# A hybrid encoder layer on eight cores: K and V of two heads on arrival, and a reordered pool mixer

## The chip, the cores and the metric

One Trainium2 chip, all 8 cores, each running the same program on its own share of the batch; nothing is exchanged between them. The metric is the device time in microseconds of the slowest core. The granted clock of TensorE is given as a share of its full 2.4 GHz.

## What is computed

One layer. RMSNorm, then one input projection whose columns are a pooling group u (1024), queries, keys and values (1024 each, eight heads of 128). Mixer A takes trailing means of u over windows of 2, 4, 8 and 16 rows on four channel groups, subtracts the token, and applies a linear map per group. Mixer B is differential attention. Both are concatenated into an output projection with a residual; then SwiGLU and a last RMSNorm.

```
u, q, k, v = split(rmsnorm(h, g_mix) @ w_in)
# mixer A, group g, w = (2, 4, 8, 16)[g]
p = mean_of_last_w_rows(u_g) - u_g
a_g = (p @ w_pool[g]) * pool_scale
# mixer B, per head; two maps of half width, mask and relative bias
o = (softmax(q0 k0 + bias) - lam * softmax(q1 k1 + bias)) @ v
b = rmsnorm(o, g_subln) * (1 - lambda_init)
h = h + concat(a, b) @ w_out
h = h + (silu(n @ w_gate) * (n @ w_up)) @ w_down       # n = rmsnorm(h, g_ffn)
```

Outputs are the normalised h, the new rows of k and v, and the last rows of u (pooling state). A core has half of the 128-row query blocks of one prompt (8 blocks), the keys of all 16 blocks, and two decoding streams of 64 rows with 2064 cached keys each: 18 tiles of x in all (16 of the prompt, one of samples, one of 16 meta rows), 1152 query rows.

## The kernel before, in words

Each engine has a program of its own, and semaphores join them. There are four stages.

**Arrival (0 to 179 us on the slowest core).** SP loads the tiles of x (1 MB each) into three buffers (`xs`); a buffer is loaded again once its tile has been squared (ACT, L916) and normalised into `xb` (DVE, L1157). PE transposes the tile (L496), ACT and DVE each evacuate half, and PE multiplies it at once with the K and V columns of NKV = 3 heads (`kv_new`, L510: 16 matmuls of 384 columns for each of the two), then turns the new keys (`k_new_turned`, L522). All of x, transposed, stays in SBUF. For the ten tiles in `STORED`, K and V leave through the buffers `kst` (ACT copy, SP store, POOL cast to bf16). POOL's queue begins with `wk3` and `wv3` (two halves each), the first weight slice, then the round trip of the relative-position table: `r8d` to DRAM, and from there `rscr`, 2176 KB, every head's row repeated for 128 partitions; then slices 1 and 2, and only then the casts. SP's queue begins with six small loads and the gain row `gbc` ahead of the first tile.

**Attention, heads 0 to 7.** Each head is 25 units of scores, exponentials (ACT) and products with V; a unit is 256 keys times 256 queries of a prompt span or a stretch of the cache. A unit near the diagonal also gets a bias from DVE before ACT may run. Between the score step and the V step of a unit PE does filler: the queries of the next head, then, for heads 0 to 4, K and V of head h + 3 out of the x in SBUF; for heads 5, 6 and 7, the pool mixer's blocks (0, 1, 2), (3, 4, 5) and (6, 7). `_order` deals the filler out by nominal cost, and all engines follow the same list.

A mixer block j (128 channels of group j // 2) has these steps: `um`, PE's projection, five pieces (L616); `us`, PE turns the state rows, DVE copies and SP stores them; `pl`, DVE's running sums, log2 of the window plus one steps over 1312 columns (L1229, L1234); and for each group `uo`, six outputs with `w_pool` (L640), which ACT scales into `abT` (L991). The sums of a block are placed after the next block's projection.

**Output projection (from 823.5 us).** `wo` is w_out in four slices of 512 columns. Slice 0 is issued on POOL's queue after the last block's projection, the other three after the last head's output has been turned. The residual `hres` is loaded by SP: four tiles once the last block's projection and the state stores are done, the rest once the last output `uo` is filled.

**SwiGLU and the last norm (to the end).** 11 groups of gate, up and down, weights streamed; not touched.

Weight slices of w_in (128 columns, 1 MB) rotate through three buffers `wsl`; each is issued by `w_issue` once its predecessor has been used.

Of the kernel before, what the change touches and what calls it, by code (L numbers as in the profile page):

```python
# [121 lines left out]
NKV = 3  # L122
# [22 lines left out]
def _mixer(blocks):  # L145
# [17 lines left out]
def _beside(h):  # L163
# [64 lines left out]
def build_program():  # L228
# [61 lines left out]
    NXS = 3  # L290
# [6 lines left out]
    Kb3 = [Kb[:, 3 * i:3 * i + 3, :] for i in range(3)]  # L297
# [12 lines left out]
    wk3 = sb("wk3", [128, 16, 384], BF16)  # L310
    wv3 = sb("wv3", [128, 16, 384], BF16)
# [82 lines left out]
    d_par, d_oh, d_r8d, d_rscr, d_st, d_g = sem("d_par"), sem("d_oh"), sem("d_r8d"), sem("d_rscr"), sem("d_st"), sem("d_g")  # L394
# [56 lines left out]
    for _i in STORED:  # L451
        CASTS += [CASTS[-1] + 1, CASTS[-1] + 3]
# [23 lines left out]
    def pe_program():  # L476
# [22 lines left out]
        def kv_new(n):  # L499
# [4 lines left out]
            for key, w, d_ in (("nk", wk3, d_wk), ("nv", wv3, d_wv)):  # L504
                b, v = take((key, n), ring(8))
                wait_all(v)
                for c in range(16):
                    if n == 0 and c % 8 == 0:
                        pe.wait_ge(d_[c // 8], 16)
                    mm = pe.matmul(bkf(b)[0:R, 0:384], lhsT=src[:, c, :], rhs=w[:, c, :], start=(c == 0), stop=(c == 15))  # L510
                mm.then_inc(full[b], 1)

        def k_new_turned(n):
# [7 lines left out]
            for x in range(3):  # L521
# [98 lines left out]
        def block_state(j):  # L620
            u = ubuf[j % 3]
            pe.wait_ge(s_u, j + 1)
# [251 lines left out]
    def act_program():  # L874
# [23 lines left out]
        def kv_out(n):  # L898
            i, r0_, R = TILES[n]
            if n in STORED:  # L900
                for x, key in enumerate(("nk", "nv")):
# [3 lines left out]
                    act.copy(out=st[0:R, 0:3, :].rearrange("p a b -> p (a b)"), in_=bkf(b)[0:R, 0:384]).then_inc(free[b], 1)  # L905
            else:
                b, nf = use[("nk", n)]
                act.wait_ge(full[b], nf)
                act.copy(out=Kb3[n % 3][0:R, :, :].rearrange("p a b -> p (a b)"), in_=bkf(b)[0:R, 0:384]).then_inc(free[b], 1)
# [58 lines left out]
        def block_out(j, t):  # L968
            u = ubuf[j % 3]
# [103 lines left out]
    def dve_program():  # L1073
# [57 lines left out]
        def v_new_out(n):  # L1131
# [3 lines left out]
            dve.tensor_copy(out=values_pair(i, R), in_=bkf(b)[0:R, 0:256].rearrange("p (a d) -> p a d", d=128))  # L1135
            dve.tensor_copy(out=values_of(2)[0:R, i, 0:128], in_=bkf(b)[0:R, 256:384]).then_inc(free[b], 1)

        def k_new_out(n):
# [4 lines left out]
            src = bkb(b)[:, 0:384].rearrange("p (a r) -> p a r", r=128)  # L1143
            dve.tensor_copy(out=kv01[:, :, c0:c0 + R], in_=src[:, 0:2, 0:R])
            dve.tensor_copy(out=keys_of(2)[:, c0:c0 + R], in_=src[:, 2, 0:R]).then_inc(free[b], 1)
# [64 lines left out]
        def state_out(j):  # L1210
            b, nf = use[("us", j)]
            dve.wait_ge(full[b], nf)
            if j >= 2:
                dve.wait_ge(d_pst[j % 2], 16 * (j // 2))
            dve.tensor_copy(out=pst[j % 2][:, :], in_=bkf(b)[0:16, 0:384]).then_inc(free[b], 1)
            if j == 0:
# [3 lines left out]
        def pooled(j, st):  # L1220

            g, cc = j // 2, j % 2
            u = ubuf[j % 3]
            cur = utmp[(st - 1) % 2] if st else u
            if st == 0 and j:
                dve.wait_ge(s_p, j)
# [3 lines left out]
            else:  # L1230
                if g:
                    b, nf = use[("uo", g - 1, 1, 2)]
# [177 lines left out]
    def pool_program():  # L1410
# [3 lines left out]
        for w, d_, c0 in ((wk3, d_wk, 2048), (wv3, d_wv, 3072)):  # L1414
            for half in range(2):
                pool.dma_start(out=w[:, 8 * half:8 * half + 8, :], in_=w_in_v[:, 8 * half:8 * half + 8, c0:c0 + 384]).then_inc(d_[half], 16)
# [319 lines left out]
```

## Time and profile before

| | |
|---|---|
| median of 3 runs | 2045.62 us (2043.74 to 2198.74) |
| the profiled execution | 2045.16 us |
| its span on core 7, the slowest | 2044.0 us |
| spans of the eight cores | 2018.4 to 2044.0 us |
| PE busy | 1859.6 us, 91% |
| DVE, ACT, POOL busy | 764.7, 472.9, 186.6 us |
| HBM read, written | 257.89 MB, 21.45 MB |

Busy time of PE counts a matmul from its start to a modelled end, so it is no measure of work at full speed; the granted clock stands beside it where it matters. In a row of windows the columns are: the stretch; its length and PE's busy time (with the number of matmuls); PE's weight loads; DVE; ACT; POOL; the granted clock; the DMA engines' busy share; GB/s. In a timeline: start, length, engine and line, operation, tile written and read, shapes, count, and in brackets the idle time before it with what ended it.

### The profile page before, as it was taken

The page shows a single profiled execution, that of the slowest core. Times are in us where ns is not written, and L with a number is a line of the kernel's source. Part 1 is how long each engine was busy: PE and PEld are TensorE (multiplying, and loading weights), DVE is VectorE, ACT ScalarE, POOL GpSimd, SP SyncE. Part 2 cuts the span into 40 slices and gives each one's busy share as a digit, 9 for nine tenths or more (in the row PEclk, how much of TensorE's full clock was granted, in tenths as well). Part 3 has the DMA queues.
Part 4 walks back from the last instruction along what each step waited for, and adds up shares of the span by engine and source line. Part 5 has one row for each costly group of instructions (what it writes and reads, how often), then busy time and mean ns, then how long its engine had stood idle before and what let it go on. Part 6 is the DMA issues. An engine that isn't in the chain of part 4 may idle for free.

```text
span 2044.0 us, 36635 instructions; the slowest of 8 cores (2018.4 to 2044.0 us)
## 1 busy us (share of the span) xinstructions
PE 1859.6 (91%) x14232; PEld 1042.6 (51%) x14232; DVE 764.7 (37%) x1520; ACT 472.9 (23%) x744; POOL 186.6 (9%) x242
## 2 busy tenths in 40 slices
PE   2799899999998875899989999999999999999995
PEld 1465677767754443344445444454545454444542
DVE  3362244344345465234103342515151423324158
ACT  2453344444444444032100000000000000000004
POOL 1102122121111000100100000000000000000000
PEclk9899899999999987899999999999999999999998
DMA  9855765676477426940776264453453553635204
GB/s 200 184 182 72 79 75 57 78 74 67 63 66 73 37 23 144 207 62 21 106 101 83 42 83 71 54 83 57 68 83 42 83 68 57 83 54 72 42 1 185
DMA packets 256991, 167.67 MB, mean 82 GB/s; under 512 B 125473, under 2 KB 245729, under 8 KB 251944
## 3 DMA queue, kind: packets, MB, share of 16 engines
q0 software_dynamic: 231888, 114.06, 45.4%
q1 hardware_dynamic: 24936, 51.26, 7.8%
q8 instruction: 119, 1.95, 0.4%
q14 instruction: 48, 0.39, 0.1%
HBM read 257.89 MB, written 21.45 MB: 137 GB/s over the span
## 4 chain that ended last, share of the span: by engine, by line
PE 78%; DMA 7%; DVE 7%; issue 4%; ACT 3%; POOL 0%; DVEq 0%; SPq 0%; ACTq 0%; POOLq 0%
PE score L844 16%; PE score L847 16%; PE bank L863 16%; PE bank L603 5%; PE bank L616 3%; PE score L818 3%; PE bank L731 3%; PE bank L818 2%; DMA xs<-xin 2%; DMA wgu<-w_up 2%; PE bank L587 2%; PE bank L510 2%; PE score L689 2%; PE bank L758 2%; PE score L510 2%
## 5 line engine op out<-in xcount | busy, mean ns | idle before, releaser
L844 PE MATMUL score<-abT,wgu 128*128 128x512 bf16 (+1 forms) x2112 | 369.0, 328 | 15.3 <-DMA wgu<-w_up 9.0
L847 PE MATMUL score<-abT,wgu 128*128 128x512 bf16 (+1 forms) x2112 | 364.7, 326 | 0.0
L863 PE MATMUL bank<-wd,actT 128*128 128x512 bf16 x1584 | 344.3, 379 | 11.0 <-DVE hres L1392 7.3
L1368 DVE TENSOR_TENSOR actT<-score,sgt 128x512 bf16<-128x512 f32 x132 | 73.7, 558 | 632.8 <-ACT sgt L1046 632.8
L1392 DVE TENSOR_TENSOR hres<-bank,hres 128x512 f32<-128x512 f32 x396 | 271.6, 691 | 69.0 <-PE bank L863 68.4
L844 PEld LDWEIGHTS score<-abT,wgu 128*128 128x128 bf16 x2112 | 179.2, 98 | 191.4 <-issue 22.2
L1046 ACT ACTIVATE sgt<-score 128x512 f32<-128x512 f32 x132 | 64.8, 491 | 915.4 <-PE score L847 915.4
L847 PEld LDWEIGHTS score<-abT,wgu 128*128 128x128 bf16 x2112 | 178.9, 98 | 166.2
L863 PEld LDWEIGHTS bank<-wd,actT 128*128 128x128 bf16 x1584 | 153.9, 98 | 198.2 <-issue 14.8
L960 ACT ACTIVATE pt<-score,cols 128x1024 bf16<-128x1024 f32 x128 | 141.7, 1113 | 219.9 <-PE score L689 113.0
L731 PE MATMUL bank<-kv,pt 128*128 128x129 bf16 x1024 | 80.4, 221 | 28.0 <-ACT pt L960 13.0
L603 PE MATMUL bank<-w,xO 128*128 128x128 bf16 x1280 | 83.3, 221 | 13.2 <-issue 8.5
L1180 DVE TENSOR_TENSOR score<-score,bt 128x512 f32<-128x512 f32 x64 | 43.9, 698 | 136.3 <-PE score L689 100.7
L1537 POOL DMA_DIRECT2D wgu<-w_gate x22 | 25.3, 1148 | 747.4 <-PE score L847 591.7
L731 PEld LDWEIGHTS bank<-kv,pt 128*128 128x128 bf16 x1024 | 64.7, 98 | 45.5 <-issue 38.0
L603 PEld LDWEIGHTS bank<-w,xO 128*128 128x128 bf16 x1280 | 73.4, 99 | 22.5 <-issue 21.9
L818 PE MATMUL score<-wo,abT 128*128 128x512 bf16 x320 | 73.0, 388 | 1.8 <-DVE abT L1255 1.8
L616 PE MATMUL bank<-xO,w 128*128 128x512 bf16 x256 | 63.4, 395 | 2.5 <-DVE kcT L1283 1.6
L818 PE MATMUL bank<-wo,abT 128*128 128x512 bf16 x256 | 57.9, 385 | 2.7 <-DMA wo<-w_out 2.7
L577 PE MATMUL bank<-xO,w 128*128 128x512 bf16 x256 | 60.1, 380 | 0.0
L818 PEld LDWEIGHTS score<-wo,abT 128*128 128x128 bf16 x320 | 31.6, 99 | 40.6 <-issue 5.4
L689 PE MATMUL score<-QT,kv 64*128 64x256 bf16 x512 | 50.6, 276 | 0.8 <-ACT QT L943 0.8
(253 smaller groups left out, 1660.7 us busy)
## 6 DMA issues: line engine op xcount, KB each, us to landing
wgu<-w_gate POOLq DMA_DIRECT2D x22, 1024.0 KB, 10.2
wgu<-w_up POOLq DMA_DIRECT2D x22, 1024.0 KB, 14.4
wd<-w_down POOLq DMA_DIRECT2D x11, 2048.0 KB, 14.5
xs<-xin SPq DMA_DIRECT2D x17, 1024.0 KB, 11.1
w<-w_in POOLq DMA_DIRECT2D x26, 512.0 KB, 9.4
y<-hres SPq DMA_DIRECT2D x9, 1024.0 KB, 3.9
ktm<-ck POOLq DMA_DIRECT2D x16, 512.0 KB, 7.8
vc<-cv POOLq DMA_DIRECT2D x16, 512.0 KB, 11.7
```

Of the source, the lines that this page charges most:

```text
L510: mm = pe.matmul(bkf(b)[0:R, 0:384], lhsT=src[:, c, :], rhs=w[:, c, :], start=(c == 0), stop=(c == 15))
L603: mm = pe.matmul(bkf(b)[:, 128 * t:128 * t + 128], lhsT=src[:, c, c0:c0 + 128], rhs=w[:, c, :], start=(c == 0), stop=(c == 15))
L616: mm = pe.matmul(bkf(b)[:, 0:n], lhsT=wsl[wi % NW][:, c, :], rhs=src[:, c, c0:c0 + n], start=(c == 0), stop=(c == 15))
L689: mm = pe.matmul(area[:, m, 256 * sl:256 * sl + 256], lhsT=kt[rows[m], k0:k0 + 128], rhs=qt[rows[m], 256 * p:256 * p + 256], start=True, s ...
L731: mm = pe.matmul(bkf(4 + q)[:, 129 * m:129 * m + 129], lhsT=pt[:, c0:c0 + 128], rhs=v_[:, 2 * i + sl, 0:129], start=(i == 0 and sl == 0 an ...
L818: mm = pe.matmul(bkf(b), lhsT=abT[:, c, tt * 128:(tt + 1) * 128], rhs=wo[cb][:, c, :], start=(c == 0), stop=(c == 15))
L844: mm = pe.matmul(bkf(bA)[:, 0:n], lhsT=wgu[pair % 2][:, c, 0, sub * 128:(sub + 1) * 128], rhs=n2T[:, c, c0:c0 + n], start=(c == 0), stop=( ...
L847: mm = pe.matmul(bkf(bB)[:, 0:n], lhsT=wgu[pair % 2][:, c, 1, sub * 128:(sub + 1) * 128], rhs=n2T[:, c, c0:c0 + n], start=(c == 0), stop=( ...
L863: mm = pe.matmul(bkf(b), lhsT=actT[g % 2][:, i, tt * 128:(tt + 1) * 128], rhs=wd[g % 2][:, i, cb * 512:(cb + 1) * 512], start=(i == 0), st ...
L960: act.activation(out=pt[:, :, :], in_=area, func=AF.Exp, bias=far, scale=ATT_SCALE).then_inc(s_pt, 1)
L1368: dve.tensor_tensor(out=actT[g % 2][:, i, c0:c0 + n], in0=bkf(b)[:, 0:n], in1=sgt[k[0] % 2][:, 0:n], op=ALU.mult).then_inc(free[b], 1)
L1392: dve.tensor_tensor(out=hv, in0=bkf(b), in1=hv, op=ALU.add).then_inc(free[b], 1)
```

## The change

K and V of only two heads are made on arrival (`NKV` 3 to 2, matmuls of 256 columns). Head 0 to 5 then carry K and V of head h + 2. The pool mixer stands beside heads 6 and 7 alone, four blocks each, in the order 6, 7, 4, 5 and 2, 3, 0, 1, so that the widest windows come first; `TURN[j]` is a block's place in that order. In the start, SP loads the first x tile before all else and the gain row after the second. POOL's table round trip, the first slice and slices 1 and 2 move in among the casts (after the sixth, seventh and ninth stored tile), and the fan-out `rscr` is split: two heads there, six after the first cache loads. Slice 0 of w_out still follows the last block's projection, which is block 1's now, and the residual follows the last steps of the mixer as before.

```diff
-NKV = 3
+NKV = 2
+
+MIX = {6: (6, 7, 4, 5), 7: (2, 3, 0, 1)}
+BLOCKS = MIX[6] + MIX[7]
+TURN = {j: i for i, j in enumerate(BLOCKS)}
+LAST = BLOCKS[-1]
...
     for j in blocks:
         out += main(j) + late
-        late = (result(j // 2 - 1) if j % 2 == 0 and j else []) + sums(j)
+        late = (result(j // 2 + 1) if j % 2 == 0 and j < 6 else []) + sums(j)
     return out, late
...
-    blocks = {5: (0, 1, 2), 6: (3, 4, 5), 7: (6, 7)}
-    late = _mixer(blocks[h - 1])[1] if h > 5 else []
-    main, own = _mixer(blocks[h])
+    late = _mixer(MIX[6])[1] if h == 7 else []
+    main, own = _mixer(MIX[h])
     if h == 7:
 
-        own += [(("pad",), 9000), (("pad",), 9000)] + [(("uo", 3, dc, t), 500) for dc in range(2) for t in range(3)]
+        own += [(("pad",), 6000)] + [(("uo", 0, dc, t), 500) for dc in range(2) for t in range(3)]
         return main[:5] + late + main[5:] + own
...
-            for key, w, d_ in (("nk", wk3, d_wk), ("nv", wv3, d_wv)):
+            for key, w, d_ in (("nk", wk2, d_wk), ("nv", wv2, d_wv)):
...
-                    mm = pe.matmul(bkf(b)[0:R, 0:384], lhsT=src[:, c, :], rhs=w[:, c, :], start=(c == 0), stop=(c == 15))
+                    mm = pe.matmul(bkf(b)[0:R, 0:256], lhsT=src[:, c, :], rhs=w[:, c, :], start=(c == 0), stop=(c == 15))
...
-            for x in range(3):
+            for x in range(2):
                 mm = pe.transpose(bkb(b)[:, 128 * x:128 * x + R], Kb3[n % 3][0:R, x, :], ident_b[0:R, 0:R])
...
         def block_out(j, t):
-            u = ubuf[j % 3]
-            if j >= 3 and t == 0:
-                act.wait_ge(s_p, j - 2)
-                b, nf = use[("us", j - 3)]
+            u = ubuf[TURN[j] % 3]
+            if TURN[j] >= 3 and t == 0:
+                act.wait_ge(s_p, TURN[j] - 2)
+                b, nf = use[("us", BLOCKS[TURN[j] - 3])]
...
-        w_issue(0)
-        for i in range(2):
-            pool.wait_ge(*gone[("r8", i)])
-        pool.dma_start(out=r8d.ap(), in_=r8[:]).then_inc(d_r8d, 16)
-        pool.wait_ge(d_r8d, 16)
-        pool.dma_start(out=rscr.ap(), in_=bass.AP(r8d, 0, [[LTOT, 8], [0, 128], [1, LTOT]])).then_inc(d_rscr, 16)
-
-        pool.wait_ge(*gone["ohc"])
-        w_issue(1)
-        w_issue(2)
...
+            if x == 5:
+                for t in range(2):
+                    pool.wait_ge(*gone[("r8", t)])
+                pool.dma_start(out=r8d.ap(), in_=r8[:]).then_inc(d_r8d, 16)
+                w_issue(0)
+            if x == 6:
+                pool.wait_ge(d_r8d, 16)
+                pool.dma_start(out=rscr.ap()[0:2], in_=bass.AP(r8d, 0, [[LTOT, 2], [0, 128], [1, LTOT]])).then_inc(d_rscr, 16)
+            if x == 8:
+
+                pool.wait_ge(*gone["ohc"])
+                w_issue(1)
+                w_issue(2)
...
+        pool.dma_start(out=rscr.ap()[2:8], in_=bass.AP(r8d, 2 * LTOT, [[LTOT, 6], [0, 128], [1, LTOT]])).then_inc(d_rscr2, 16)
         pool.dma_start(out=wp[:], in_=w_pool.ap().rearrange("g (cc p) d -> p g cc d", p=128)).then_inc(d_wp, 16)
...
     def sp_program():
+        sp.dma_start(out=xs[0][:], in_=xin.ap()[R_SAMP:R_SAMP + 128, :]).then_inc(d_xs[0], 16)
...
-        sp.dma_start(out=gbc[:], in_=gmix.ap().partition_broadcast(128)).then_inc(d_g, 16)
-
...
-        for n in range(NXS):
-            x_load(n)
+
+        x_load(1)
+        sp.dma_start(out=gbc[:], in_=gmix.ap().partition_broadcast(128)).then_inc(d_g, 16)
+        x_load(2)
...
-        b, nf = use[("um", 7, 2)]
+        b, nf = use[("um", LAST, 2)]
         sp.wait_ge(full[b], nf)
         sp.dma_start(out=hres[:, 0:4, :], in_=bass.AP(xin, 128 * D, [[D, 128], [256 * D, 4], [1, D]])).then_inc(d_h[0], 16)
-        b, nf = use[("uo", 3, 1, 2)]
+        b, nf = use[("uo", 0, 1, 2)]
```

## Rows read from the trace of the kernel before

**Rows 1.** Windows of core 7: arrival, a K/V head, heads 5, 6 and 7.

```profile
0.00:60.00 60.00, 20.48 (x129) 12.84 (x130) 16.69 (x37) 17.93 (x25) 6.08 (x12) 0.94 0.98 198
...
103.00:179.00 76.00, 76.00 (x583) 49.85 (x581) 36.81 (x71) 36.51 (x60) 7.17 (x18) 0.97 0.43 135
...
346.40:420.40 74.00, 69.96 (x974) 52.50 (x973) 29.49 (x93) 32.90 (x47) 13.90 (x20) 1.00 0.64 70
...
569.40:642.50 73.10, 66.02 (x634) 39.07 (x635) 34.28 (x93) 34.49 (x54) 11.45 (x13) 0.95 0.73 68
642.50:731.80 89.30, 71.06 (x660) 41.09 (x659) 42.99 (x101) 40.56 (x66) 10.37 (x13) 0.97 0.49 46
731.80:814.50 82.70, 58.38 (x558) 35.70 (x556) 48.62 (x105) 37.72 (x58) 4.48 (x5) 0.85 0.50 91
```

**Rows 2.** Timeline of PE in the arrival, core 7.

```profile
30.94 1.87 PE L496 MATMUL score<-ident_b,xb 128*128 128x128 bf16 x16 [30.94 <-DVE xb L1157]
...
53.27 2.72 PE L510 MATMUL score<-wv,xHS 128*128 128x384 bf16 x8 [6.80 <-DMA wv<-w_in]
...
102.66 1.87 PE L496 MATMUL bank<-ident_b,xb 128*128 128x128 bf16 x16 [7.92 <-DVE xb L1157]
...
156.36 2.76 PE L510 MATMUL bank<-wk,xF 128*128 128x384 bf16 x16
158.96 2.76 PE L510 MATMUL score<-wv,xF 128*128 128x384 bf16 x16
...
162.62 2.76 PE L510 MATMUL bank<-wk,xO 128*128 128x384 bf16 x16
```

**Rows 3.** DMA issues, median us to landing: two from 0 to 60, one from 120.

```profile
xs<-xin SPq DMA_DIRECT2D x6, 1024.0 KB, 12.9
...
gbc<-g_mix SPq DMA_DIRECT2D x1, 1024.0 KB, 17.2
...
xs<-xin SPq DMA_DIRECT2D x4, 1024.0 KB, 6.6
```

**Rows 4.** Timelines of ACT, DVE and POOL in the arrival.

```profile
43.18 1.91 ACT L916 ACTIVATE junk<-xs 128x2048 bf16<-128x2048 f32 x1 [7.68 <-DMA xs<-xin]
...
46.01 2.35 DVE L1157 SCALAR_TENSOR_TENSOR xb<-xs,cols,gbc 128x2048 bf16<-128x2048 f32 x1 [0.17 <-DVE cols L1152]
...
63.71 1.13 POOL L1431 DMA_DIRECT2D rscr<-r8d  x1 [23.61 <-DMA r8d<-r]
```

**Rows 5.** The chain at 192 us (start, length), and a group of head 5.

```profile
192.78 1.73 PE bank L577 x8
...
L616 PE MATMUL bank<-xHS,w 128*128 128x256 bf16 x48 | 5.8, 273 | 0.0
```

**Rows 6.** Groups of head 6, then two of head 7: busy, mean ns, idle before.

```profile
L640 PE MATMUL bank<-pb,wp 128*128 128x512 bf16 (+1 forms) x24 | 5.8, 347 | 6.3 <-ACT abT L991 4.2 <-ACT u L979 2.0
...
L731 PE MATMUL bank<-kv,pt 128*128 128x129 bf16 x128 | 10.3, 225 | 13.1 <-ACT pt L960 9.7 <-DVE wdiff L1205 3.5
...
L1229 DVE TENSOR_TENSOR ut<-ut 128x1310 f32<-128x1310 f32 x3 | 4.6, 1523 | 0.3
```

**Rows 7.** Timelines of POOL, SP and PE and DMA issues, before the projection.

```profile
772.70 1.18 POOL L1499 DMA_DIRECT2D wo<-w_out  x1 [37.59 <-PE bank L616]
...
791.32 0.40 SPq L1650 DMA_DIRECT2D hres<-xin  x1
812.62 0.40 SPq L1653 DMA_DIRECT2D hres<-xin  x1
...
796.45 0.37 PE L738 MATMUL bank<-kv,pt 16*128 16x129 bf16 x2 [2.55 <-ACT pt L963]
...
849.59 8.43 PE L818 MATMUL bank<-wo,abT 128*128 128x512 bf16 x32 [2.75 <-DMA wo<-w_out]
...
hres<-xin SPq DMA_DIRECT2D x2, 4096.0 KB, 17.9
wo<-w_out POOLq DMA_DIRECT2D x1, 2048.0 KB, 18.3
```

More of the change, by code:

```diff
@@ L296, in build_program @@
     Kb = sb("Kb", [128, 10, 128], BF16)
-    Kb3 = [Kb[:, 3 * i:3 * i + 3, :] for i in range(3)]
+    Kb3 = [Kb[:, 2 * i:2 * i + 2, :] for i in range(3)]
     QT = [sb(f"QT{i}", [128, NQ], BF16) for i in range(2)]
@@ L904, in kv_out @@
                     st = staged(2 * STORED.index(n) + x, 1)
-                    act.copy(out=st[0:R, 0:3, :].rearrange("p a b -> p (a b)"), in_=bkf(b)[0:R, 0:384]).then_inc(free[b], 1)
+                    act.copy(out=st[0:R, 0:2, :].rearrange("p a b -> p (a b)"), in_=bkf(b)[0:R, 0:256]).then_inc(free[b], 1)
             else:
@@ L908, in kv_out @@
                 act.wait_ge(full[b], nf)
-                act.copy(out=Kb3[n % 3][0:R, :, :].rearrange("p a b -> p (a b)"), in_=bkf(b)[0:R, 0:384]).then_inc(free[b], 1)
+                act.copy(out=Kb3[n % 3][0:R, :, :].rearrange("p a b -> p (a b)"), in_=bkf(b)[0:R, 0:256]).then_inc(free[b], 1)
         for n in range(NT + 3):
@@ L1134, in v_new_out @@
             dve.wait_ge(full[b], nf)
-            dve.tensor_copy(out=values_pair(i, R), in_=bkf(b)[0:R, 0:256].rearrange("p (a d) -> p a d", d=128))
-            dve.tensor_copy(out=values_of(2)[0:R, i, 0:128], in_=bkf(b)[0:R, 256:384]).then_inc(free[b], 1)
+            dve.tensor_copy(out=values_pair(i, R), in_=bkf(b)[0:R, 0:256].rearrange("p (a d) -> p a d", d=128)).then_inc(free[b], 1)
         def k_new_out(n):
@@ L1142, in k_new_out @@
             dve.wait_ge(full[b], nf)
-            src = bkb(b)[:, 0:384].rearrange("p (a r) -> p a r", r=128)
-            dve.tensor_copy(out=kv01[:, :, c0:c0 + R], in_=src[:, 0:2, 0:R])
-            dve.tensor_copy(out=keys_of(2)[:, c0:c0 + R], in_=src[:, 2, 0:R]).then_inc(free[b], 1)
+            src = bkb(b)[:, 0:256].rearrange("p (a r) -> p a r", r=128)
+            dve.tensor_copy(out=kv01[:, :, c0:c0 + R], in_=src[:, :, 0:R]).then_inc(free[b], 1)
         for n in range(NT + 4):
@@ L1230, in pooled @@
             else:
-                if g:
-                    b, nf = use[("uo", g - 1, 1, 2)]
+                if g < 3:
+                    b, nf = use[("uo", g + 1, 1, 2)]
                     dve.wait_ge(full[b], nf)
@@ L1413, in pool_program @@
         pool.affine_select(out=ident_f[:], in_=ident_f[:], pattern=[[-1, 128]], compare_op=ALU.is_equal, fill=0.0, base=0, channel_multiplier=1).then_inc(s_const, 1)
-        for w, d_, c0 in ((wk3, d_wk, 2048), (wv3, d_wv, 3072)):
+        for w, d_, c0 in ((wk2, d_wk, 2048), (wv2, d_wv, 3072)):
             for half in range(2):
-                pool.dma_start(out=w[:, 8 * half:8 * half + 8, :], in_=w_in_v[:, 8 * half:8 * half + 8, c0:c0 + 384]).then_inc(d_[half], 16)
+                pool.dma_start(out=w[:, 8 * half:8 * half + 8, :], in_=w_in_v[:, 8 * half:8 * half + 8, c0:c0 + 256]).then_inc(d_[half], 16)
         def w_issue(i, after=None):
@@ L1508, in pool_program @@
                     w_issue(SLICE_AT[(kind[0], lab[1])] + NW, lab[:3])
[L1509 removed]
+                    if kind == "um" and lab[1] == LAST:
                         b, nf = use[lab[:3]]
```

39 lines of the change are left out of this document (19 added, 20 removed).

## The prediction

> **What bounds the kernel now.** The profiled execution took 2045.16 us for a span of 2044.0 us on core 7, so about 1 us lies outside the span, and it stands within 0.5 us of the median of the three runs (2045.62). I work on core 7's clock and add the difference to the median. The stretches come first, from the table of windows [rows 1]. From 0 to 179 us the 18 tiles of x arrive: PE is busy for 20 of the first 60 us, while DMA is busy for 98% of them; from 103 to 179 PE never pauses and DMA falls to 43%. So the arrival has two halves: the loads set the first, PE the second. A head that carries K and V of another (346 to 420) takes 74.0 us with PE busy 70.0: PE sets it. The mixer heads are another matter: head 5 takes 73.1 with PE busy 66.0, head 6 89.3 with 71.1, head 7 82.7 with 58.4 at a granted clock of 0.85 of full. In heads 6 and 7 PE stands idle for 18 and 24 us. Everything after 823.5 us is a dense chain of matmuls that the change does not touch, except for the loads that open it.
>
> Next the arrival in order of time [rows 2]. PE waits for the second half of the V weights until 53.3 us, and for a late x tile until 102.7. After that the period is 156.36 to 162.62, 6.26 us a tile: 2.60 for K (16 matmuls of 384 columns, 162.5 ns each), 2.60 for V, and 1.06 of transposes.
>
> **The arrival, part by part.** K and V of two heads are 32 matmuls of 256 columns in place of 384. No row has a 256-column matmul at this place; the mixer's 48 of them took 5.8 us, 121 ns each [rows 5], pipeline ends included; two thirds of 162.5 is 108. So K and V cost 3.5 to 3.9 us, and with 0.9 for x's transposes and 0.11 for two of K the period is 4.5 to 4.9; I take 4.7. The Trainium skill's TensorE: Matmul & The Clock Gate (Part 2, Back-to-back issue gap) gives N/2.4 + 2.5 ns from start to start, which is 109 ns for 256 columns and agrees with the 162.5 ns shown for 384. By the rule alone the period would be 4.5, and 17 tiles would end 3.4 us sooner.
>
> Can the rest keep 4.7? Of a tile ACT has the square, the root, half the evacuation and copies of K and V, DVE the normalisation and the other half: about 4.1 us a tile each by their busy time in the 76 us of PE's half (36.5 and 36.8 us, for the nine tiles still normalised there) [rows 1], before they too lose a third of their K and V copies. That is close under 4.7. The loads: three buffers of x, and a buffer is held from the square's start at 43.2 to the end of the normalisation at 48.4, 5.2 us [rows 4]. A load takes 12.9 us to land in the first 60 us and 6.6 after 120 us, where the queues have thinned out [rows 3]. The loads allow (6.6 + 5.2) / 3 = 3.9 to (12.9 + 5.2) / 3 = 6.0 us a tile. Two things that crowd them leave: the table fan-out of 2176 KB shrinks to two heads' quarter, and three weight slices are issued later. How much engine time they leave no row tells; the bounds of the period hold it.
>
> When does the paced part start? Tile 0 is now first in SP's queue, so it comes well before the 30.9 at which PE first transposed it [rows 2], but normalising waits for the gain row, whose DMA is moved behind two loads and took 17 us before [rows 3]: x0 is transposed at about 25. That is then covered: PE must wait for the V weights anyway. The last of these landed at 53 [rows 2]; they keep their number of packets, with two thirds of the bytes, and nothing shortens their start. I take 47 (bounds 40 and 53). POOL no longer waits 23.6 us for its table round trip in front of the first casts [rows 4], so nothing of PE's stands behind it. Sum: 47 + 2.5 for the first V + 17 x 4.7 = 129.5, say 131 us against 178.7: **minus 48** (minus 40 to minus 56).
>
> Cover that goes: the last two slices are now issued two tiles before the end, 9 us each, just ahead of the cache loads on POOL's queue, and the other six heads' tables go behind these. Queries of head 0 (8 us) and of head 1 cover the slices. I add **2** to head 0 (0 to 8).
>
> **Heads 5 to 7.** Head 5 turns from mixer to K/V head: 74.0 for 73.1, with PE work of 70. One mixer block is 32 matmuls of 512 columns (eight take 1.73 us in the chain of waits) and 16 of 256 columns (121 ns each), 8.8 us [rows 5]; one group's output is 12 matmuls, 2.9 us [rows 6]. Head 6's 71.1 us at a clock of 0.97 are some 69 at full clock, so it lost 20 of its 89; head 5's 66.0 at 0.95 are 63, a loss of 10; head 7's 58.4 at 0.85 are about 51, a loss of 32. Head 6 goes from three blocks and two outputs to four and one: 69 + 8.8 - 2.9 = 75. Head 7 goes from two blocks and two outputs to four and three: 51 + 17.6 + 2.9 = 71.5. So this work must go where PE was idle. What made it idle? DVE's sums: each step over 1312 columns takes 1.5 us [rows 6], a block of width w has log2 w + 1 of them, and behind them in DVE's order stand the bias additions of the next scores. In head 7 two runs of five stand together at the end without filler, and PE waits 9.7 us for probabilities [rows 6]; outputs queue behind ACT's 0.7 us (6.3 us of waits in head 6). I set the new order out from the planner's costs. In head 6 the sums of block 6 come right after the scores of the third span (before the differences that free the output banks: about 4.7 us of stall), those of block 7 just around the last near unit (5.5), block 4's at the end (3.6, as now), six outputs (2.5), and a few as in any K/V head: 19. In head 7 the short sums fall between blocks; 18 outputs cost 9.5, the rest 5.5: 15. So head 6 takes 94 and head 7 86.5. Heads 5 to 7: 74 + 94 + 86.5 = 254.5 against 245.1: **plus 9**. With head 5's loss of 10 in both it were 240.5 (minus 5); with head 6's 20 in both 260.5 (plus 15); these estimated stalls are the least certain part, and I leave 5 more above.
>
> **The opening of the output projection.** The first slice of w_out is issued after the last block, at 772.7, 51 us before its use, and takes 18.3 [rows 7]; now the last block stands ahead of unit 19 of 25. That unit began at 796.5 [rows 7], 27 us before the projection; six more outputs ahead of the end make it about 33. It still lands. But SP's loads of the residual, issued at 791.3 and 812.6, wait for the state stores and the last output: both now go out 10 to 15 us before the projection, 9 MB at 18 us for 4 MB [rows 7]. They share the engines with the second slice, which already came 2.75 us late at 849.6. At equal turns it lands some 32 us after its issue in place of 26: **plus 6** (0 to 20). The Trainium skill's DMA: Bandwidth & Descriptors (Queues, rings and completion order) says that an engine takes turns between queues at packet granularity. The residual's packets are the longer ones, so by that rule the slice would come after nearly all of the residual, near 35 us, and the loss would be 9.
>
> **Sum:** -48 + 2 + 9 + 6 = -31; 2045.6 - 31 = 2014.6, which I give as 2014. Two per cent, about what a measurement of this kernel tells from no change, is 41 us, to 2004.7 or 2086.5.
>
> **Rivals.** (A) The mixer heads absorb the moved work as well as head 5 did, and the projection opens as before: -50 + 2 - 5 + 2 = -51, 1995. For it: PE's idle time of 42 us in two heads, and the widest sums now have blocks behind them. Against it: head 6 already had three blocks of filler and lost 20 us. (B) The projection waits for its loads in earnest: residual and two slices are 17.8 MB of source that used to start 51 us ahead and now start 33 ahead, the bulk at 15. If it drains at the 200 GB/s of the arrival, the second slice is 20 us late, and with head 6 at 100: -48 + 2 + 16 + 20 = -10, 2035. (C) The side on which it gets slower: the loads, not PE, pace the whole arrival. From 30.9 to 102.7 eight tiles came at 9.0 us each [rows 2]. If that holds for all, the last transposes stand at 25 + 17 x 9.0 = 178 and K and V end at 189: +10, with the other terms +27, 2073. It decides at 7.4 us a tile (then -17 for the arrival cancels the 17 of the rest), which needs loads that take 17 us to land; the rows show 12.9 at worst in the median, with the tables still there.
>
> **Chances.** The forecast (2005 to 2025) 0.52, A 0.27, B 0.15, C 0.06. Faster by over 2% is A and a little of the forecast's edge: 0.30. Within 2% 0.65, slower 0.05. With the arrival's term at -56 rival A reaches 1985, with the projection's at +30 rival B 2045. The range leaves out the outer thirds of A and B, and C: 1989 to 2038.
>
> **What would show it.** The arrival's last V matmul near 131 us, with 4.7 us from tile to tile, and a wait for the V weights near 47. K/V heads of 74 us six times over. Head 6 longer than head 7, the waits of PE for ACT's probabilities no longer 9 us in one piece. PE's wait for w_out's second slice about 9 us. I would be wrong if a period of 5.5 or more stands in the arrival (DVE and ACT then bound it), if heads 6 and 7 stay under 170 together, or if the projection waits for the residual.

## The result and the profile after

The changed kernel takes 2058.47 us, the median of six executions; the kernel before, run beside it, takes 2047.73, also of six. The ratio is 1.0053, 95% interval 1.0031 to 1.0075: slower by half a per cent, where 2014 was forecast. That is less than the two per cent that the prediction counts as a change, but it is clear of 1. Some executions run slower as a whole, with a lower granted clock on one or both dies, and all ratios and comparisons here leave them out; of experiment 4 two others remain, so that it has no interval.

The profiled execution took 2058.0 us. Its slowest core is core 4, with a span of 2057.0 us. Core 7, which the prediction goes by, has 2051.4 (2044.0 before).

First the stretches, from the table of windows of core 7 of the changed kernel (columns: stretch, its length, busy time of PE, PE's weight loads, DVE, ACT and GpSimd, granted clock, DMA's share, GB/s). The second stretch is new here; the others answer to [rows 1].

```profile
0.00:60.00 60.00, 25.08 (x207) 19.55 (x208) 22.64 (x44) 24.03 (x36) 7.44 (x14) 0.94 0.83 189
60.00:111.00 51.00, 45.22 (x493) 40.85 (x490) 34.09 (x48) 35.37 (x58) 6.83 (x13) 1.00 0.79 218
103.00:140.50 37.50, 29.99 (x298) 26.82 (x296) 15.30 (x23) 14.39 (x25) 7.60 (x10) 0.91 0.46 106
326.90:400.90 74.00, 69.94 (x975) 52.55 (x973) 29.48 (x93) 32.86 (x47) 13.91 (x20) 1.00 0.59 70
549.70:623.70 74.00, 69.93 (x974) 52.57 (x973) 29.45 (x93) 32.83 (x47) 13.87 (x21) 1.00 0.61 70
623.70:723.60 99.90, 78.72 (x696) 44.87 (x694) 49.80 (x104) 39.34 (x65) 12.54 (x15) 0.95 0.58 56
723.60:818.70 95.10, 78.46 (x670) 44.73 (x668) 49.41 (x107) 44.16 (x74) 5.64 (x6) 0.91 0.41 66
```

The arrival ends at 140.5 instead of 178.9, and PE is no longer busy without pause in its second half. A K/V head takes the same 74.0, head 5 is now one of them, and heads 6 and 7 take 99.9 and 95.1 where they took 89.3 and 82.7.

Next PE's timeline on the same core (start, length, line, output and inputs, count; in brackets the idle time ahead and what ended it). It answers to [rows 2] and to the PE row of [rows 7].

```profile
45.39 1.87 PE L514 MATMUL score<-wv,xHS 128*128 128x256 bf16 x8 [6.23 <-DMA wv<-w_in]
...
101.24 1.05 PE L500 MATMUL bank<-ident_b,xb 128*128 128x128 bf16 x16 [1.29 <-DVE xb L1159]
...
103.88 1.91 PE L514 MATMUL score<-wv,xO 128*128 128x256 bf16 x16
105.62 0.28 PE L526 MATMUL score<-ident_b,Kb 128*128 128x128 bf16 x2
...
111.69 1.05 PE L500 MATMUL score<-ident_b,xb 128*128 128x128 bf16 x16 [1.29 <-DVE xb L1159]
...
122.57 1.86 PE L500 MATMUL bank<-ident_b,xb 128*128 128x128 bf16 x16 [6.22 <-DVE xb L1159]
...
140.54 7.07 PE L581 MATMUL bank<-xO,w 128*128 128x512 bf16 x32
...
167.25 1.01 PE L663 MATMUL bank<-ident_b,ktm 128*128 128x128 bf16 x8 [14.64 <-DMA ktm<-ck]
...
678.45 1.03 PE L735 MATMUL bank<-kv,pt 128*128 128x129 bf16 x8 [7.52 <-DVE wdiff L1207]
...
858.97 1.44 PE L822 MATMUL bank<-wo,abT 128*128 128x512 bf16 x3 [7.95 <-DMA wo<-w_out]
```

Four things are to be seen. Every second tile (those whose K and V are stored) PE waits 1.29 us for the normalised x, so two tiles take 111.69 - 101.24 = 10.45 us, 5.2 each. One tile near the end is 6.2 late. The cache keys of head 0 come 14.6 us late. And w_out's second slice comes 7.95 late, where it came 2.75 late before.

Between the first slice of w_out (794.06) and the others (827.43) SP issues the residual in one lump; in [rows 7] the two loads stood 21 us apart:

```profile
810.26 0.40 SPq L1658 DMA_DIRECT2D hres<-xin  x1
816.81 0.40 SPq L1661 DMA_DIRECT2D hres<-xin  x1
```

Here are core 7's accounts, from the same rows of both timelines. Arrival: -38.4 us. From its end to GpSimd's mask of head 1: 96.7 before, 115.8 after, +19.1. Heads 1 to 5: +0.5. Heads 6 and 7, from GpSimd's mask of head 6 to its issue of the last three slices of w_out: 177.4 to 200.4, +23.0. From there to the first gate matmul: 143.0 to 149.0, +6.0. Sum +10.2, and that matmul starts 10.2 us later (966.24 to 976.39). Behind it this core is 2.8 us shorter, without an edit there.

### The profile page after: what moved, and what is told of

Its sections match the earlier page's. It is cut to its first block, busy times and chain, and to the rows that moved or that the text cites. A ratio compares the mean times of both kernels' runs of the same rounds, so it can differ in the third digit from the quotient of the medians.

```text
span 2057.0 us, 37469 instructions; the slowest of 8 cores (2031.7 to 2057.0 us)
## 1 busy us (share of the span) xinstructions
PE 1854.0 (90%) x14540; PEld 1070.0 (52%) x14704; DVE 764.0 (37%) x1500; ACT 473.8 (23%) x752; POOL 192.2 (9%) x243
## 4 chain that ended last, share of the span: by engine, by line
PE 77%; DMA 8%; DVE 7%; issue 4%; ACT 3%; DVEq 0%; POOL 0%; ACTq 0%; POOLq 0%; SPq 0%
PE score L848 16%; PE score L851 16%; PE bank L867 15%; PE bank L607 6%; PE bank L620 3%; PE bank L735 3%; PE score L822 3%; PE bank L822 2%; DMA wv<-w_in 2%; DMA wgu<-w_up 2%; PE bank L591 2%; PE score L693 2%; DMA wo<-w_out 1%; PE bank L762 1%; DVE hres L1394 1%
## 5 line engine op out<-in xcount | busy, mean ns | idle before, releaser
L851 PEld LDWEIGHTS score<-abT,wgu 128*128 128x128 bf16 x2112 | 178.9, 98 | 166.1
L867 PEld LDWEIGHTS bank<-wd,actT 128*128 128x128 bf16 x1584 | 153.9, 98 | 198.5 <-issue 15.1
L964 ACT ACTIVATE pt<-score,cols 128x1024 bf16<-128x1024 f32 x128 | 142.0, 1114 | 209.4 <-PE score L693 110.7
L607 PE MATMUL bank<-w,xO 128*128 128x128 bf16 x1536 | 98.1, 219 | 5.9 <-ACT kst L940 5.6
L607 PEld LDWEIGHTS bank<-w,xO 128*128 128x128 bf16 x1536 | 86.5, 98 | 16.6 <-issue 15.7
L1426 POOL DMA_DIRECT2D w<-w_in x28 | 32.6, 1165 | 220.0 <-PE bank L620 71.2
## 6 DMA issues: line engine op xcount, KB each, us to landing
wd<-w_down POOLq DMA_DIRECT2D x11, 2048.0 KB, 12.8
vc<-cv POOLq DMA_DIRECT2D x16, 512.0 KB, 12.8
```

What stands on the lines that cost most here:

```text
L607: mm = pe.matmul(bkf(b)[:, 128 * t:128 * t + 128], lhsT=src[:, c, c0:c0 + 128], rhs=w[:, c, :], start=(c == 0), stop=(c == 15))
L851: mm = pe.matmul(bkf(bB)[:, 0:n], lhsT=wgu[pair % 2][:, c, 1, sub * 128:(sub + 1) * 128], rhs=n2T[:, c, c0:c0 + n], start=(c == 0), stop=( ...
L867: mm = pe.matmul(bkf(b), lhsT=actT[g % 2][:, i, tt * 128:(tt + 1) * 128], rhs=wd[g % 2][:, i, cb * 512:(cb + 1) * 512], start=(i == 0), st ...
L964: act.activation(out=pt[:, :, :], in_=area, func=AF.Exp, bias=far, scale=ATT_SCALE).then_inc(s_pt, 1)
```

## The experiments

The kernels are compared by marks in the timelines of one execution each, as means over the eight cores (us from the start). "Mask" is GpSimd's memset in a bias tile: the first of the kernel for head 0, and for the others the one at the head's start, which is for the tile of the next head. "Slices" is GpSimd's issue of w_out's last three slices; "gate" the first gate matmul. The first mask also waits for the bias rows' loads, so it isn't the arrival's end; where that is needed it is given, as the start of the first matmul of the queries. Up to head 1 the changed kernel, 6 and 7 are the same program, and their marks for head 1 differ by 4.6 us between executions (245.7, 241.2, 241.1); a difference of that size there says little by itself.

| kernel | mask of head 0 | of head 1 | of head 6 | slices | gate | heads 6 and 7 | slices to gate |
|---|---|---|---|---|---|---|---|
| before | 191.6 | 271.4 | 641.0 | 818.6 | 959.1 | 177.6 | 140.5 |
| changed | 157.7 | 245.7 | 616.8 | 818.9 | 967.2 | 202.1 | 148.3 |
| 1 narrow blocks first | 158.1 | 243.3 | 614.6 | 813.2 | 953.3 | 198.6 | 140.1 |
| 2 old start | 169.6 | 245.6 | 616.9 | 818.5 | 965.5 | 201.6 | 147.0 |
| 3 start alone, on before | 176.7 | 266.2 | 635.8 | 813.4 | 954.3 | 177.6 | 140.9 |
| 4 = 1 + head 0's loads in order | 151.9 | 230.5 | 601.6 | 800.1 | 940.1 | 198.5 | 140.0 |
| 5 = 3 + head 0's loads in order | 175.3 | 252.1 | 621.0 | 798.5 | 939.2 | 177.5 | 140.7 |
| 6 thin sums, on changed | 155.4 | 241.2 | 612.6 | 798.6 | 946.8 | 186.0 | 148.2 |
| 7 residual early, on changed | 155.3 | 241.1 | 612.3 | 814.5 | 955.4 | 202.2 | 140.9 |
| 8 = 4 + square ahead | 141.5 | 218.7 | 590.3 | 787.8 | 927.4 | 197.6 | 139.5 |
| 9 = 8 + first sums on GpSimd | 142.1 | 218.8 | 590.2 | 787.0 | 926.8 | 196.8 | 139.9 |
| 10 thin sums, on before | 188.7 | 268.0 | 635.0 | 790.3 | 930.0 | 155.2 | 139.8 |
| 11 = 5 + square ahead | 175.4 | 252.9 | 627.1 | 804.4 | 944.2 | 177.3 | 139.8 |

**1. Narrow blocks first.** The old order of blocks in the two heads; the outputs' order follows.

```diff
-MIX = {6: (6, 7, 4, 5), 7: (2, 3, 0, 1)}
+MIX = {6: (0, 1, 2, 3), 7: (4, 5, 6, 7)}
```

> The changed kernel with the mixer's blocks in the old order (0 to 3 beside head 6, 4 to 7 beside head 7). Theory one (the order is what the heads lose by: the widest sums fall on the third span): heads 6 and 7 get 5 to 10 us shorter than the 200 us that they take in the changed kernel. Theory two (the heads lose by the work itself, four blocks a head, and a wide block's sums cost the same wherever they stand): within 5 us of 200, or longer, as the two runs of five sums come back to the end of head 7 with little filler behind them (PE then waits 5 to 9 us in one piece).

Ratio 0.9986 (0.9962 to 1.0010), against 1.0053 for the change. The order costs 3.5 us in heads 6 and 7, less than the 5 that theory one asked for, and 8 in the projection, which neither theory named. So theory two stands for the heads: most of their loss isn't the order's. With narrow blocks first the two residual loads left 24 and 12 us ahead of the slices (core 7: 781.50 and 793.48, slices at 805.44), and PE waited 1.49 for the second slice.

**2. The old start.** The changed kernel with the gain row ahead of x, and the table's trip and three slices ahead of the casts.

> The changed kernel with the start of the kernel before: gain row ahead of the first x tile, table round trip and three weight slices in front of the casts, all eight heads' tables at once. Theory one (the two late slices and the late tables hold back the first cache tile): PE's first cache transposes wait 2 us in place of 12 to 17, the arrival itself ends later by some 8 us (26 to 30 us of other traffic in its loads), so the total stays within 6 us of the changed kernel. Theory two (the cache tile is late because the arrival ends sooner, whatever is queued): the wait stays over 10 us and the total is slower than the changed kernel by 8 or more.

Ratio 1.0070 (1.0048 to 1.0092). The arrival ends at 159.7 us, 19 later than in the changed kernel (140.9) where some 8 were expected; the first mask is 12 later, head 1's at the same time. No core waits over 2.3 us for its first cache keys. Theory one holds in all but the size: what the new start gains in the arrival is lost in head 0.

**3. The start alone**, on the kernel before.

> The kernel before with the changed start alone (first tile first, gain row and tables and slices late, three heads on arrival). PE sets the second half of the arrival here at 6.26 us a tile, so what the start gives is an earlier begin: theory one says PE ends the arrival 12 to 18 us sooner than at 178.9, and gives back 3 to 15 at the first cache tile; net 2 to 10 us faster than before. Theory two (the begin is bound by the V weights): the arrival ends 5 us sooner at most, and the kernel is slower than before by up to 8.

Ratio 0.9968 (0.9947 to 0.9989). The same with three heads on arrival: its end comes 16 us sooner (181.3 to 165.3), the first mask 15, head 1's 5. Experiments 2 and 3 leave one question: what takes 10 us in head 0? In the changed kernel DMA's share on core 7 is 0.9 or more from 138 to 180 us, and these are in flight (the view of DMA issues from 120 to 180: count, KB each, median us to landing):

```profile
rscr<-r8d POOLq DMA_DIRECT2D x1, 1632.0 KB, 49.5
w<-w_in POOLq DMA_DIRECT2D x3, 512.0 KB, 27.4
ktm<-ck POOLq DMA_DIRECT2D x3, 512.0 KB, 17.3
...
wp<-w_pool POOLq DMA_DIRECT2D x1, 512.0 KB, 51.0
```

**4 and 5. Head 0's loads in the order of their use**, on experiment 1 and on experiment 3. Nothing is left out of them; the same loads are issued in the order of their use, some of them one or two heads later.

```diff
             if x == 8:
                 pool.wait_ge(*gone["ohc"])
                 w_issue(1)
-                w_issue(2)
...
-        for s in range(2):
-            cache_k(0, s)
-            cache_v(0, s)
-        (tables of heads 2 to 7; the pooling weights)
+        cache_k(0, 0)
+        cache_k(0, 1)
+        w_issue(2)
+        cache_v(0, 0)
+        cache_v(0, 1)
...
+ (tables 2, 3 after "km" of head 0; 4 to 7 after "km" of head 1; pooling weights after "vm" of head 2)
```

> The changed kernel with the narrow blocks first (as in the run before) and, new here, the loads around head 0 in the order of their use: weight slice 2 behind the two cache-key loads, tables of heads 2 and 3 inside head 0, of heads 4 to 7 inside head 1, pooling weights inside head 2. Theory (the waits of 2 to 20 us for cache keys, and one of 12 us for a slice, come from 4 MB that was moved from the arrival's first half to its end and shares the engines there): the stretch from the first mask to head 1's mask falls from 87 us (mean of the cores) to about 77, the waits for cache keys to 3 us or less, the ratio to the kernel before from 0.9986 to about 0.993. Rival (DMA is the bound of head 0 whatever the order, with its share at 0.99 from 135 to 203 us): the wait moves to slices or values of head 0 and the ratio stays within 0.997 to 1.000.

> The kernel before (K and V of three heads on arrival, mixer in heads 5 to 7) with the changed start and the same order of loads in head 0 as in the other run of this batch. Its start alone gave 0.9968: the first cache transposes came 15 us sooner, head 1's mask only 5 us. If the 10 us lost between are the moved loads, head 1's mask comes at about 258 us (266 with the start alone, 271 before) and the ratio falls to about 0.993. If they are something else (the loads' total), it stays at 0.997.

Experiment 4: two executions of 2025.2 and 2026.0 us, beside 2041 to 2051 for the kernel before; head 1's mask 12.8 us sooner than in experiment 1. All of that lies behind the arrival, which ends at 142.0 in experiment 1 and 141.8 in 4. The worst wait for cache keys of any core was 16.9 us in the changed kernel and 20.4 in experiment 1; now it is this one, on core 5:

```profile
157.83 0.61 PE L663 MATMUL bank<-ident_b,ktm 128*128 128x128 bf16 x8 [2.72 <-DMA ktm<-ck]
```

Experiment 5: ratio 0.9906 (0.9872 to 0.9939); head 1's mask at 252.1, 14 us sooner than with the start alone (arrival's end 165.3 and 164.8). The theory holds, and the rival that the loads' total binds falls: with these loads spread over heads 0 to 2 in the order of use, the stretch from first mask to head 1's takes 78.5 and 76.8 us, where it took 79.9 before the change. Which of the moved issues matters most these runs don't tell apart. The two also price the move of the K and V work by itself, with all else alike: first mask -23.4, heads 6 and 7 +21.0, and at the gate 940.1 against 939.2. It cancels.

**6 and 10. Thin sums**: the doublings of the window sums over 32 columns (left out: the sums elsewhere, so that the mixer's output is another), on the changed kernel and on the one before.

```diff
-mark(dve.tensor_tensor(out=utmp[st % 2][:, sh:UW], in0=cur[:, sh:UW], in1=cur[:, 0:UW - sh], op=ALU.add))
+mark(dve.tensor_tensor(out=utmp[st % 2][:, sh:sh + 32], in0=cur[:, sh:sh + 32], in1=cur[:, 0:32], op=ALU.add))
```

> The changed kernel with its window sums over 32 columns in place of some 1311 (left out: the rest of the sums, so the mixer's output is not the reference's): DVE's 20 steps of 1.5 us in heads 6 and 7 shrink to about 0.2 each, 26 us of DVE time, nothing of PE's. Theory 1 (the forecast's: the sums stand in front of score additions and differences, and make PE idle there): heads 6 and 7 together fall from 202 us by 15 or more, to 187 or less, ratio to before about 0.998. Theory 2 (the moved blocks are PE work that found no idle time, since the idle time is that of the chain scores, additions, probabilities of a head without enough filler between, and of outputs at ACT): they stay above 196, ratio above 1.002.

> The kernel before with its window sums over 32 columns (left out: the rest of the sums). In the changed kernel this took 16 us from heads 6 and 7. If the sums cost the kernel before about as much in heads 6 and 7 (177.6 to 168 or less) and head 5 up to 5 us, then TensorE's idle time there was theirs all along, was not free for the moved blocks, and the change could not win it back. If it takes 5 us or less, the sums became a cost only with eight blocks in two heads.

Experiment 6: ratio 0.9941 (0.9920 to 0.9962), heads 6 and 7 202.1 to 186.0. Experiment 10, one execution of 2025.26 us: 177.6 to 155.2. The windows from head 6's mask to the slices, on core 0, in this order: before, before with thin sums, changed, changed with thin sums.

```profile
640.83:817.56 176.73, 125.50 (x1188) 75.48 (x1199) 93.27 (x215) 78.50 (x126) 11.52 (x13) 0.89 0.46 81
```

```profile
641.16:795.78 154.62, 125.41 (x1187) 75.11 (x1187) 68.59 (x212) 75.99 (x120) 11.50 (x13) 0.90 0.53 91
```

```profile
614.87:815.54 200.67, 155.98 (x1353) 88.97 (x1350) 101.46 (x221) 82.97 (x140) 14.89 (x17) 0.90 0.49 69
```

```profile
611.29:797.14 185.85, 152.22 (x1339) 89.39 (x1350) 75.15 (x221) 83.26 (x140) 14.92 (x17) 0.91 0.54 77
```

Length less PE's busy time is its idle time: 51.2, 29.2, 44.7 and 33.6 us. So the sums made 22 us of idle time before and make 11 now (3.8 more of the 14.8 us that thin sums take from the changed kernel here is busy time), and the rest, 29 to 34, has other causes. One is PE's wait for the mixer's outputs at ACT, which grew with the change and which thin sums leave as it is; here before, changed, and changed with thin sums (busy, mean ns, idle ahead):

```profile
L640 PE MATMUL bank<-pb,wp 128*128 128x512 bf16 (+1 forms) x48 | 12.0, 355 | 9.1 <-ACT abT L991 6.8 <-ACT u L979 2.0 <-ACT u L982 0.2
```

```profile
L644 PE MATMUL bank<-pb,wp 128*128 128x512 bf16 (+1 forms) x48 | 11.6, 352 | 12.1 <-ACT abT L995 10.9 <-DVE pb L1236 1.1
```

```profile
L644 PE MATMUL bank<-pb,wp 128*128 128x512 bf16 (+1 forms) x48 | 11.7, 355 | 11.3 <-ACT abT L995 11.2
```

Another is the last head's normalisation (6.1 us in all four). The forecast's mechanism, that the sums make PE idle, was right. DVE is busy for only 93.3 of the 176.7 us before, so it is where the sums stand among DVE's steps and not their total that makes PE wait. This wait before (core 0)

```profile
786.55 1.03 PE L731 MATMUL bank<-kv,pt 128*128 128x129 bf16 x8 [9.04 <-ACT pt L960]
```

has no match with thin sums, where no wait for probabilities is longer than 1.72 us; in its place stands

```profile
766.64 0.61 PE L731 MATMUL bank<-kv,pt 128*128 128x129 bf16 x8 [1.44 <-ACT pt L960]
```

But of 51 us of idle time the three moved blocks, 30.5 us of PE's time, filled only 6.5. The second theory of experiment 6, that the sums have no part, falls, but a part of the larger rest, the outputs at ACT, is of the kind that it names.

**7. The residual early**, on the changed kernel.

```diff
                     store(lab)
+                elif lab == ("um", LAST, 2, 1):
+                    b, nf = use[("um", LAST, 2)]
+                    sp.wait_ge(full[b], nf)
+                    sp.dma_start(out=hres[:, 0:4, :], ...)
                 elif kind == "us":
```

> The changed kernel with the first residual load issued as soon as the last block's matmuls are done, ahead of the last state stores on SP's queue: some 32 us before the projection in place of 17. Theory (the second slice of w_out waits because both residual loads, 8 MB, go out 10 to 17 us ahead of it): PE's wait for that slice falls from 8 to 3 us or less, and the stretch from the issue of the other slices to the first gate matmul from 148.5 to 142; ratio to before about 1.002. Rival (the first slice, issued at nearly the same time, is the one that suffers, or the blocks' order itself costs): the stretch stays at 147 to 149, ratio 1.005.

Ratio 0.9996 (0.9977 to 1.0015). Slices to gate 140.9, as before the change, and on core 7 the loads stand 24 us apart again:

```profile
787.68 0.40 SPq L1649 DMA_DIRECT2D hres<-xin  x1
811.34 0.40 SPq L1662 DMA_DIRECT2D hres<-xin  x1
```

```profile
848.40 7.07 PE L822 MATMUL bank<-wo,abT 128*128 128x512 bf16 x32 [2.71 <-DMA wo<-w_out]
```

So the projection's 8 us come from the first residual load leaving late, and not from the order of the blocks as such. It left 17 us ahead of the slices, behind the state stores on SP's queue, because the last block's projection ends later in the wide-first order (slice 0 of w_out, issued right after it, leaves 33 us ahead of the others on core 7, against 45 in experiment 1).

**8. The square ahead**, on experiment 4. ACT squares the x tile four further on ahead of its copy of a tile's V.

```diff
                 for x, key in enumerate(("nk", "nv")):
+                    if x == 1:
+                        square(n + 4)
                     b, nf = use[(key, n)]
                     act.wait_ge(full[b], nf)
```

The reason is in the changed kernel's arrival, core 7. PE's V ends where L526 starts, at 105.62; ACT copies it (105.99), squares the next tile (106.25), waits on itself and takes the root; DVE normalises; PE transposes at 111.69. That is 6.1 us from V's end (the expectation's 5.8 is a little short), of which PE fills 4.8 with the next tile's work and waits 1.29:

```profile
105.99 0.37 ACT L909 COPY kst<-score 128x256 f32<-128x256 f32 x1 [1.37 <-PE score L514]
106.25 1.91 ACT L920 ACTIVATE junk<-xs 128x2048 bf16<-128x2048 f32 x1
```

```profile
108.75 0.16 DVE L1154 RECIPROCAL cols<-cols 128x1 f32<-128x1 f32 x1 [2.45 <-ACT cols L922]
109.08 2.35 DVE L1159 SCALAR_TENSOR_TENSOR xb<-xs,cols,gbc 128x2048 bf16<-128x2048 f32 x1 [0.17 <-DVE cols L1154]
```

> The run with narrow blocks first and head 0's loads in order of use, and one thing more: in the arrival ScalarE squares the next x tile ahead of its copy of the tile's V, in place of behind it. Theory (the 5.2 us a tile are no engine's busy time but a loop: V's matmuls end, ScalarE copies them, squares the tile four further on, VectorE normalises it, and only then can TensorE transpose it; 0.4 + 2.4 + 0.3 + 2.4 us and the hops make 5.8, TensorE has 4.5 of work to cover them, and waits 1.3 us on each stored tile): the waits of 1.29 us vanish, the pace becomes 4.5 to 4.7 us a tile, the arrival ends 8 to 10 us sooner, and the ratio to before goes from 0.991 (its fast runs) to about 0.987. Rival (loads or VectorE's own time set the pace): the wait goes to the x loads, the pace stays at 5.1 or more, the time as in the run without it.

Ratio 0.9862 (0.9808 to 0.9915). The first mask is 10.4 us sooner than in experiment 4, and so is the arrival's end (131.4 for 141.8). The waits of 1.29 us are gone on all eight cores. Core 7's tiles now come at 4.5 us, from 96.59 to 105.59 for two, with no wait:

```profile
96.59 1.06 PE L500 MATMUL bank<-ident_b,xb 128*128 128x128 bf16 x16
...
101.09 0.61 PE L500 MATMUL score<-ident_b,xb 128*128 128x128 bf16 x8
...
105.59 1.06 PE L500 MATMUL score<-ident_b,xb 128*128 128x128 bf16 x16
...
114.01 1.69 PE L500 MATMUL bank<-ident_b,xb 128*128 128x128 bf16 x16 [3.76 <-DVE xb L1167]
```

The wait at 114 is of another kind. ACT had waited for the load of that tile:

```profile
108.58 1.91 ACT L910 ACTIVATE junk<-xs 128x2048 bf16<-128x2048 f32 x1 [4.22 <-DMA xs<-xin]
```

So a load is late next; such a wait stands near the arrival's end on every core.

**11. The square ahead with three heads**, on experiment 5: the control of 8.

> The kernel before (three heads on arrival, mixer in heads 5 to 7) with the changed start, head 0's loads in order of use, and the square ahead of the V copy: what took 11 us from the arrival of two heads. Theory (the loop of 5.8 us binds only where TensorE has less than that per tile; with three heads it has 6.26): nothing is gained, the first mask stays at 175 us (mean of the cores), the ratio at 0.990 or 0.991. Rival (the square's place costs time whatever TensorE has to do, so moving the K and V work was not what made room for the gain): the first mask comes 4 us sooner or more, the ratio falls to 0.988 or less.

Ratio 0.9903 (0.9866 to 0.9940), arrival's end 164.9 against 164.8, first mask 175.4 against 175.3: nothing gained, as the theory says. (Heads 1 to 5 took 374.2 us here and 368.9 in experiment 5; no run explains this.) By the marks the move of K and V now pays, 927.4 against 944.2 at the gate; by the ratios, 0.9862 and 0.9903, the intervals overlap and it isn't settled.

**9. First sums on GpSimd**, on experiment 8: each block's first doubling moves from DVE to GpSimd, with a semaphore between them.

> The run with the square ahead, and the first doubling of each block's window sum on GpSimd in place of VectorE (8 adds over 1311 columns). Theory (VectorE's sums stand in front of what TensorE waits for in heads 6 and 7; with none of them these heads took 16 us less, with 20 of 28 steps gone): 8 steps of 1.5 us fewer give 3 to 8 us, heads 6 and 7 from 198.5 to about 193, the ratio 0.003 lower than without. Rival (GpSimd's add is slower, some 3 us or more, VectorE waits for it at the next step, or weight loads queue behind it): heads 6 and 7 stay at 198 or go up to 205.

Ratio 0.9846 (0.9769 to 0.9922), heads 6 and 7 197.6 to 196.8. The groups of GpSimd and of DVE on core 0 (busy, mean ns, idle ahead):

```profile
L1549 POOL TENSOR_TENSOR ut<-u 128x1311 f32<-128x1311 f32 x8 | 18.9, 2366 | 56.2 <-PE bank L629 46.7 <-DVE pb L1247 9.3 <-POOL ut L1543 0.2
```

```profile
L1242 DVE TENSOR_TENSOR ut<-ut 128x1310 f32<-128x1310 f32 (+2 forms) x12 | 18.2, 1520 | 7.6 <-POOL ut L1549 7.1
L1247 DVE SCALAR_TENSOR_TENSOR pb<-ut,u 128x1296 bf16<-128x1296 f32 x8 | 12.1, 1509 | 3.1 <-POOL ut L1549 1.8 <-DVE ut L1242 1.1 <-DVE ut L1227 0.2
```

That is 0.8 us gained where the theory asked for 3 to 8, so the rival is nearer: an add takes 2.37 us there, and DVE, which saves 12 us of adds, waits 8.9 for them (7.1, and 1.8 ahead of the last step). Experiments 8 and 9 are the fastest versions, some 28 to 31 us under the kernel before, and not told apart.

## Why the prediction was wrong

**The arrival, -48, measured -38.4 on core 7.** The start was right: V weights at 45.4 for 47, and the 256-column matmuls take (105.62 - 103.88) / 16 = 109 ns. The Trainium skill's TensorE: Matmul & The Clock Gate (Part 2, Back-to-back issue gap) gives the same 109. What failed is the step "Can the rest keep 4.7?": it compared busy times of ACT and DVE (4.1 us a tile) with the period. Busy times were lower still (35.4 and 34.1 us in 51 for ten tiles), and yet the period was 5.2. A chain of 6.1 us through ACT and DVE stood between V of one tile and the transposes of a later one, and PE had covered it with 6.26 us of work a tile. The change left 4.8 us of cover. Experiments 8 and 11 show it. On core 7 PE then waits 13.8 us behind the V weights: six waits of 1.2 or 1.3 us, 7.6 in all, and the one of 6.22. Its own work there was 81.3 us for 82.4, and the V weights came 1.6 sooner: 129.5 - 1.6 - 1.1 + 13.8 = 140.6, where 140.5 was measured.

The late tile has to do with the new start. A tile waited for near the arrival's end stands on every core of the changed kernel, after 115 us and with 2.4 to 8.1 us; in experiment 2, with the old start, PE's waits for tiles behind 106 us are none over 1.4 on any core. The tables and a weight slice are issued at that time in the new start (97 to 108 us on core 7), but no run moved these alone.

**"Cover that goes", +2, measured +19.1.** This is the largest miss. The text named the slices and the tables behind the cache loads, and priced only how late the slices might be. It didn't ask what shares the engines with the cache keys: 2.7 MB (1632 KB of tables and two slices of 512 KB) were moved out of a stretch in which PE waited for x anyway, into the one in which DMA was about to be the bound. Experiments 4 and 5 bring head 1's mask 12.8 and 14.1 us forward, by the place of the issues alone.

**Heads 5 to 7, +9, measured +24** (74.0 + 99.9 + 95.1 = 269.0 against 245.1 in the same stretches). Head 5 was right to 0.1. The estimated stalls of heads 6 and 7 were 34 us and PE's idle time was 37.8, near enough. The step that failed is "are some 69 at full clock ... about 51": PE's busy time was reduced to full clock before the blocks were added, 146.5 us in all, and the sum then left it there. The work itself was right: the measured busy times times the granted clock, 78.7 x 0.95 + 78.5 x 0.91, make 146.2. But the heads ran at 0.95 and 0.91, and busy time was 157.2. Added to the busy times as they stood, 71.1 + 5.9 and 58.4 + 20.5, the sum is 155.9. That step is worth 10.7 of the 15 us, the stalls 3.8. Experiments 6 and 10 add to this (on core 0) that three quarters of the idle time left (33.6 of 44.7 us) isn't the sums', and that this part was nearly as long before (29.2), with 30 us less of filler. The waits for outputs at ACT and for the last head's normalisation, 11 and 6 us, are half of it; the rest is open.

**The projection, +6, measured +6.0**, with PE's wait at 7.95 us for a forecast of about 9; experiments 1 and 7 show the cause as forecast: residual loads that leave just ahead of the slices. The Trainium skill's DMA: Bandwidth & Descriptors (Queues, rings and completion order) says that an engine takes turns between queues packet by packet, and the prediction's estimate from that rule was 9. The loss was 6.0 on core 7 and 7.8 in the mean over the cores, between the two estimates, so no run here decides between them.

Of the rivals, A (the mixer heads absorb the work) is excluded by their length, +24 where it had -5. C (+27) lies nearest to the measured +10.2 of core 7 in the total, B (-10) next, and neither has the mechanism: C's loads at 9.0 us a tile are excluded by the pace of 5.2, and B has 20 in the projection for a measured 6, and -48 and +2 in the arrival and head 0 for a measured -38.4 and +19.1. No one term took the time out of the range: with head 0's miss of 17 alone the sum is 2014.6 + 17.1 = 2031.7, still under 2038. It took head 0 (off by 17.1), heads 5 to 7 (15) and the arrival (9.6) together, and all three lie outside the bounds that the prediction gave them (0 to 8, at most plus 20, and minus 40 to minus 56).

## What to carry to other kernels

Before counting on a shorter pace from less work on one engine, follow the longest chain through the others from that engine back to it: where it is longer than the work that engine has meanwhile, the engine waits for the difference, whatever the busy shares say. Time saved by moving a load later is only saved if the stretch that it moves into has DMA to spare; order loads there by first use. When work is added to a stretch with idle time, remove a cause of the idle time first: filler took 6.5 us of 51, taking the sums out took 22. And a stretch that has run below full clock is added to with its busy time as it stands, unless there is a reason for the clock to rise.

## What the runs showed of the hardware

- The same program on two cores of one execution differed by 10 us in heads 6 and 7. In the changed kernel core 4 took 210.1 us from mask to slices, core 5 200.4. The windows from 656 to 831 us show the granted clock, core 4 first; PE is idle for 43.8 and 42.1 us in them:

```profile
656.00:831.00 175.00, 131.25 (x1087) 74.79 (x1093) 88.66 (x178) 68.37 (x115) 10.76 (x11) 0.83 0.41 66
656.00:831.00 175.00, 132.94 (x1126) 74.97 (x1125) 89.27 (x180) 67.85 (x114) 16.45 (x16) 0.89 0.46 84
```

- An f32 add of 128 x 1311 takes 2.37 us on GpSimd and 1.50 on DVE. DVE's sums wait for GpSimd's in experiment 9, so it doesn't show the two adding side by side.
- The table fan-out, 1632 KB in rows of 2176 bytes, took 49.5 us to land beside loads for SBUF; 544 KB of it took 19.5 in experiment 4 (core 5).
